# Feed-forward output products of a decoder trunk on 8 cores: from three split fp32r products to one plain fp32 product

## What was changed

The eleven output units of each feed-forward stage (22 of the 99) are no longer split. TensorE multiplies them as plain fp32, four matmuls for a unit where twelve fp32r ones stood, from the whole `h`, which now has room for all 22 hidden tiles; VectorE no longer makes `h_hi` and `h_lo` in these stages. The slots of the leading parts are dealt among the 77 units that are still split, the counters follow, and the bounds up to which VectorE takes splits in the last two rounds are set anew. The mixer's and the short convolution's output units stay as they were.

```diff
+PLAIN_GROUPS = tuple(range(NQ))
+PLAIN = {ffn_out_units(l)[i] for l in range(DEPTH) for i in PLAIN_GROUPS}
...
-RAW_SLOT, HI_SLOT = slots_of(RING, RING_LATE, 2), slots_of(HI, HI_LATE, HI)
+RAW_SLOT = slots_of(RING, RING_LATE, 2, list(range(N_UNITS)))
+HI_SLOT = slots_of(HI, HI_LATE, HI, [n for n in range(N_UNITS) if n not in PLAIN])
...
-        h = sb("h", [P, 2, 2, NT])
+        h = sb("h", [P, NF, NT])
...
-        act_g, c_gate = sb("act_g", [P, 2, 2, NT]), sb("c_gate", [P, 2, 2, NT])
+        c_gate = sb("c_gate", [P, 2, 2, NT], F32, at[0])
+        act_g = sb("act_g", [P, 2, 2, NT])
...
         def wait_split(e, n):
 
-            e.wait_ge(lo_made, n + 1)
+            if n in PLAIN:
+                e.wait_ge(loaded[RAW_SLOT[n]], 16 * turn_of(RAW_SLOT, n))
+            else:
+                e.wait_ge(lo_made, splits_up_to(n))
...
+            def project_plain(un, kk, norm):
+
+                wait_split(e, un)
+                w = raw(un).rearrange("p (k c) -> p k c", k=2)
+                for i in range(2):
+                    for f in range(2):
+                        mm = e.matmul(ps[0:NT, ACCUM[i], :], h[:, kk + f, :], w[:, f, i * HALF:(i + 1) * HALF], start=kk + f == 0, stop=kk + f == NF - 1)
+                    if kk + 2 == NF:
+                        mm.then_inc(out_done, 1)
+                if kk + 2 < NF:
+                    mm.then_inc(unit_used, 1)
...
                     if i >= LAG:
-                        e.wait_ge(h_ready, H_FIRST[l] + i - LAG + 1)
-                        project(un, h_hi, h_lo, 2 * (i - LAG), NF, norm + 1)
+                        g = GROUP[l] + i - LAG
+                        if plain_group[g]:
+                            e.wait_ge(sem("h_whole"), g + 1)
+                            project_plain(un, 2 * (i - LAG), norm + 1)
+                        else:
+                            e.wait_ge(h_ready, N_MIXOUT + h_splits(g))
+                            project(un, h_hi, h_lo, 2 * (i - LAG), NF, norm + 1)
...
@@ scalar and vector, split_to
+                    if n in PLAIN:
+                        continue
...
@@ vector, ffn
-                    if i < NQ:
-                        split_to(U_FFN[l] + 2 * i + max(0, i - LAG) + 1 + AHEAD + {NQ - 2: 1, NQ - 1: -2}.get(i, 0))
+                    split_to(U_FFN[l] + (2 * i + max(0, i - LAG) + 1 + AHEAD if i < NQ - 2 else 3 * NQ + min(0, i - NQ)))
...
@@ vector, hidden
-                if n >= 2:
-                    e.wait_ge(h_ready, N_MIXOUT + n - 1)
-                e.tensor_tensor(h[:, n % 2, :, :], u[:, i % 3, 0:2, :], act_g[:, i % 2, :, :], ALU.mult).then_inc(sem("h_whole"), 1)
-                parts_of_h(n, i)
+                e.tensor_tensor(h[:, 2 * i:2 * i + 2, :], u[:, i % 3, 0:2, :], act_g[:, i % 2, :, :], ALU.mult).then_inc(sem("h_whole"), 1)
+                if not plain_group[n]:
+                    parts_of_h(n, i)
```

More of the change, by code:

```diff
@@ L84, with ffn_out_units, slots_of, splits_up_to @@
 N_UNITS = U_FFN[1] + 3 * NQ
-def slots_of(few, many, again):
-    first = U_FFN[0]
+def ffn_out_units(l):
+    at, out = U_FFN[l], []
+    for i in range(NQ + LAG):
+        at += 2 * (i < NQ)
+        if i >= LAG:
+            out.append(at)
+            at += 1
+    return out
+PLAIN_GROUPS = tuple(range(NQ))
+PLAIN = {ffn_out_units(l)[i] for l in range(DEPTH) for i in PLAIN_GROUPS}
+def slots_of(few, many, again, units):
+    first = sum(n < U_FFN[0] for n in units)
     old = [(first + i) % few for i in range(few)]
     late = old[:again] + list(range(few, many)) + old[again:]
-    return [n % few for n in range(first)] + [late[(n - first) % many] for n in range(first, N_UNITS)]
+    return {n: m % few if m < first else late[(m - first) % many] for m, n in enumerate(units)}
 def unit_before(slots, n):
-    return next((m for m in range(n - 1, -1, -1) if slots[m] == slots[n]), None)
+    return next((m for m in range(n - 1, -1, -1) if m in slots and slots[m] == slots[n]), None)
 def turn_of(slots, n):
-    return slots[:n + 1].count(slots[n])
-RAW_SLOT, HI_SLOT = slots_of(RING, RING_LATE, 2), slots_of(HI, HI_LATE, HI)
+    return sum(slots[m] == slots[n] for m in slots if m <= n)
+RAW_SLOT = slots_of(RING, RING_LATE, 2, list(range(N_UNITS)))
+HI_SLOT = slots_of(HI, HI_LATE, HI, [n for n in range(N_UNITS) if n not in PLAIN])
+def splits_up_to(n):
+    return sum(m <= n for m in HI_SLOT)
 def columns(sizes):
@@ L403, in build, with h_splits @@
         h_ready, out_done, x_ready = sem("h_ready"), sem("out_done"), sem("x_ready")
-        H_FIRST = {"mix": 0, 0: N_MIXOUT, "sc": N_MIXOUT + NQ, 1: N_MIXOUT + NQ + N_GROUPS}
+        plain_group = [i in PLAIN_GROUPS for i in range(NQ)]
+        plain_group = plain_group + [False] * N_GROUPS + plain_group
+        def h_splits(g):
+            return plain_group[:g + 1].count(False)
         GROUP = {0: 0, "sc": NQ, 1: NQ + N_GROUPS}
@@ L419, in bank_free @@
             elif NQ <= g < NQ + N_GROUPS:
-                e.wait_ge(h_ready, H_FIRST["sc"] + g - NQ + 1)
+                e.wait_ge(h_ready, N_MIXOUT + h_splits(g))
             else:
@@ L838, in rows_of @@
                         if first:
-                            e.wait_ge(hi_made, un + half + 1)
+                            e.wait_ge(hi_made, splits_up_to(un + half))
                             e.wait_ge(sem("x_hi_made"), 2 * norm + half + 1)
@@ L906, in _ @@
                 if j >= SC_LAG:
-                    e.wait_ge(h_ready, H_FIRST["sc"] + j - SC_LAG + 1)
+                    e.wait_ge(h_ready, N_MIXOUT + h_splits(GROUP["sc"] + j - SC_LAG))
                     project(un, h_hi, h_lo, 2 * (j - SC_LAG), KD, 2)
@@ L1136, in split_to @@
                     at_split[0] += 1
-                    e.wait_ge(hi_made, n + 1)
+                    if n in PLAIN:
+                        continue
+                    e.wait_ge(hi_made, splits_up_to(n))
                     e.tensor_tensor(low(n), raw(n), lead_of(n).bitcast(F32), ALU.subtract).then_inc(lo_made, 1)
@@ L1446, in hidden @@
                 e.wait_ge(sem("silu_made"), NQ * l + i + 1)
-                if n >= 2:
-                    e.wait_ge(h_ready, N_MIXOUT + n - 1)
-                e.tensor_tensor(h[:, n % 2, :, :], u[:, i % 3, 0:2, :], act_g[:, i % 2, :, :], ALU.mult).then_inc(sem("h_whole"), 1)
-                parts_of_h(n, i)
+                e.tensor_tensor(h[:, 2 * i:2 * i + 2, :], u[:, i % 3, 0:2, :], act_g[:, i % 2, :, :], ALU.mult).then_inc(sem("h_whole"), 1)
+                if not plain_group[n]:
+                    parts_of_h(n, i)
             def parts_of_h(n, i):
+                t = slice(2 * i, 2 * i + 2)
                 e.wait_ge(sem("h_whole"), n + 1)
-                e.tensor_copy(h_hi[:, 2 * i:2 * i + 2, :], h[:, n % 2, :, :]).then_inc(sem("h_hi_made"), 1)
-                e.wait_ge(sem("h_hi_made"), n + 1)
-                e.tensor_tensor(h_lo[:, 2 * i:2 * i + 2, :], h[:, n % 2, :, :], h_hi[:, 2 * i:2 * i + 2, :].bitcast(F32), ALU.subtract).then_inc(h_ready, 1)
+                e.tensor_copy(h_hi[:, t, :], h[:, t, :]).then_inc(sem("h_hi_made"), 1)
+                e.wait_ge(sem("h_hi_made"), h_splits(n))
+                e.tensor_tensor(h_lo[:, t, :], h[:, t, :], h_hi[:, t, :].bitcast(F32), ALU.subtract).then_inc(h_ready, 1)
             norm(0, U_FFN[0] - 1)
@@ L1480, in _ @@
                 link(ins)
-                e.wait_ge(h_ready, N_MIXOUT + g - 1)
-                e.tensor_tensor(h[:, g % 2, :, :], t[:, 0:2, :], b[:, 0:2, :], ALU.mult).then_inc(sem("h_whole"), 1)
+                e.tensor_tensor(h[:, 2 * j:2 * j + 2, :], t[:, 0:2, :], b[:, 0:2, :], ALU.mult).then_inc(sem("h_whole"), 1)
                 parts_of_h(g, j)
```

## The computation

```python
def conv_ffn(x, s_ffn, w_in, w_dw, b_dw, w_out):
    u = x @ w_in                                   # 1024 -> 2*2816
    c, s_ffn = causal_dwconv(u, s_ffn, w_dw, b_dw) # width 3
    a, g = jnp.split(c, 2, axis=-1)
    return (jax.nn.silu(g) * a) @ w_out, s_ffn     # 2816 -> 1024

x = layer_norm(ALPHA * x + h, ...)                 # after the mixer
h, sf = conv_ffn(x, ...)
x = layer_norm(ALPHA * x + h, ...)                 # after the stage
```

## The kernel as it stood

| quantity | value |
|---|---|
| time, median of 3 runs | 466.03 us (465.99 to 467.0) |
| the profiled execution's own time | 467.83 us |
| its span on the slowest core, core 7 | 466.0 us |
| spans of the 8 cores | 458.7 to 466.0 us |
| busy over the span: TensorE, VectorE, ScalarE | 421.5, 371.7, 276.8 us |
| subtraction that makes the low part of a unit | 2.3 us each on VectorE |
| DMA | 114.62 MB, mean 246 GB/s |

### One profiled run, no edit

One profiled execution on the slowest core, in us unless ns is written; L12 is line 12 of the kernel. 1 busy time (PEld: TensorE's weight loads), 2 busy tenths in 40 slices (PEclk: granted clock), 3 DMA queues, 4 the chain that ended last, 5 costly groups with the idle time before them and its releaser, 6 DMA issues.

```text
span 466.0 us, 6493 instructions; the slowest of 8 cores (458.7 to 466.0 us)
## 1 busy us (share of the span) xinstructions
PE 421.5 (90%) x2466; PEld 312.3 (67%) x2466; DVE 371.7 (80%) x661; ACT 276.8 (59%) x342; POOL 28.3 (6%) x40
## 2 busy tenths in 40 slices
PE   8899498999999998999999969899978999999963
PEld 7769497999999966566555535577744666655531
DVE  2448694753760578999999997989999999999985
ACT  3537630312531565798878875478544997987920
POOL 4005200000132000100000000000000000000000
PEclk9969798999999998999999997899998999999978
DMA  7999500222601999999999999799995999999200
GB/s 150 321 333 328 203 2 1 90 92 91 207 1 54 347 304 334 352 321 325 342 347 335 346 344 337 246 319 322 342 363 188 307 331 335 351 346 362 85 10 23
DMA packets 17713, 114.62 MB, mean 246 GB/s; under 512 B 2189, under 2 KB 2453, under 8 KB 5010
## 3 DMA queue, kind: packets, MB, share of 16 engines
q1 hardware_dynamic: 16306, 109.94, 70.3%
q0 software_dynamic: 1376, 4.26, 2.9%
HBM read 112.35 MB, written 1.84 MB: 245 GB/s over the span
## 4 chain that ended last, share of the span: by engine, by line
PE 49%; DVE 38%; ACT 5%; issue 3%; DMA 3%; SPq 1%; DVEq 0%; ACTq 0%
DVE w_lo L1138 15%; PE ps L587 14%; PE ps L589 13%; PE ps L588 13%; DVE late_lo L1138 7%; DMA w_raw<-w_units 3%; ACT w_hi L933 2%; DVE x_tok L1406 1%; DVE xn L1402 1%; DVE ln_stats L1394 1%; DVE xn L1393 1%; DVE u L1440 1%; PE ps L842 1%; SPq L491 1%; DVE u L1436 1%
## 5 line engine op out<-in xcount | busy, mean ns | idle before, releaser
L1138 DVE TENSOR_TENSOR w_lo<-w_raw,w_hi 128x2048 fp32r<-128x2048 f32 x58 | 131.4, 2296 | 22.4 <-ACT w_hi L933 22.3
L933 ACT ACTIVATE w_hi<-w_raw 128x2048 fp32r<-128x2048 f32 x58 | 108.6, 1913 | 6.7 <-DMA w_raw<-w_units 6.7
L587 PE MATMUL ps<-w_hi,xp_hi 128*128 128x256 f32 (+1 forms) x280 | 85.1, 304 | 1.5 <-DVE w_lo L1153 1.5
L588 PE MATMUL ps<-w_hi,xp_lo 128*128 128x256 f32 (+1 forms) x280 | 81.6, 291 | 0.0
L589 PE MATMUL ps<-w_lo,xp_hi 128*128 128x256 f32 (+1 forms) x280 | 81.5, 291 | 0.0
L587 PE MATMUL ps<-w_hi,x_hi 128*72 128x512 f32 (+1 forms) x156 | 58.7, 376 | 0.7 <-DVE late_lo L1138 0.7
L588 PE MATMUL ps<-w_hi,x_lo 128*72 128x512 f32 (+1 forms) x156 | 58.6, 376 | 0.0
L587 PEld LDWEIGHTS ps<-w_hi,xp_hi 128*128 128x128 f32 (+1 forms) x280 | 53.3, 190 | 6.1 <-issue 3.5
L589 PE MATMUL ps<-w_lo,x_hi 128*72 128x512 f32 (+1 forms) x148 | 55.6, 375 | 0.0
L588 PEld LDWEIGHTS ps<-w_hi,xp_lo 128*128 128x128 f32 (+1 forms) x280 | 53.6, 191 | 0.0
L589 PEld LDWEIGHTS ps<-w_lo,xp_hi 128*128 128x128 f32 (+1 forms) x280 | 53.4, 191 | 0.0
(11 more groups left out here) (253 smaller groups left out, 708.2 us busy)
## 6 DMA issues: line engine op xcount, KB each, us to landing
w_raw<-w_units SPq DMA_DIRECT2D x72, 1024.0 KB, 10.7
late_raw<-w_units SPq DMA_DIRECT2D x27, 1024.0 KB, 11.8
rows<-ln_rows POOLq DMA_DIRECT2D x8, 288.0 KB, 7.7
xp_raw<-x_slots SPq DMA_DIRECT2D x4, 512.0 KB, 9.7
w_raw<-w_units SPq DMA_DIRECT2D x2, 512.0 KB, 10.5
tabs<-tabs_in SPq DMA_DIRECT2D x1, 817.0 KB, 17.0
ret_new<-f_r POOLq DMA_DIRECT2D x1, 768.0 KB, 10.8
ss_r<-ret_in SPq DMA_DIRECT2D x1, 512.0 KB, 24.7
```

The lines of the kernel that those rows point to most:

```text
L587: e.matmul(out, hi, wh, start=start, stop=False)
L588: e.matmul(out, lo, wh, start=False, stop=False)
L933: e.activation(lead_of(n), raw(n), ACT.Copy).then_inc(hi_made, 1)
L1138: e.tensor_tensor(low(n), raw(n), lead_of(n).bitcast(F32), ALU.subtract).then_inc(lo_made, 1)
```

## Timing with the edit

The kernel now needs 1.0% less time.

| kernel | time | ratio to before, 95% interval |
|---|---|---|
| before | 466.03 us (465.99 to 467.0, 3 runs) | |
| changed | 461.61 us (461.27 to 462.29, 4 runs) | 0.990, 0.988 to 0.992 |

A fourth run of before, of 486.27 us, lies in a slower state of the chip and is left out. The change makes the kernel 1.0% faster, 4.6 us. From the page of the changed kernel: spans, busy time, chain of waits, and one of the groups of plain matmuls.

The account below looks back on a forecast made before the run. VectorE was taken to set the pace of steady feed-forward rounds, with TensorE the limit after the change. Ends saving 8.2 us less rounds costing 4.3 us gave about 4 us: 462.0 us, range 457.5 to 467.0.

Parts of the forecast that it names:

- a saving at the end of each feed-forward stage: Eighth output unit to LayerNorm: without splits, 12.9 us in place of 16.9 us; 8.2 us saved in both stages.
- a cost in the rounds before it: Seven feed-forward rounds per stage: a round takes 9.3 us, about 0.2 us more; about 4.3 us lost in both stages.
- TensorE would become the limit: Steady feed-forward rounds: VectorE falls from setting the 9.14 us pace to about 6.4 us; TensorE then needs 9.3 us.
- The case in which a plain matmul takes well over 0.89 us: Feed-forward stages: weight loads show, rounds take 9.8 us, tails save only 6 us; about 471 us; slower given 0.18.
- The clock: Stage end: after idling 4.14 us TensorE works at 0.43 us a matmul; without splits, units run at full clock.

## Looking back

### Why the prediction was right, and where its reasons were incomplete

The prediction said 462.0 us (457.5 to 467.0); 461.61 us was measured. It had two terms, a saving at the end of each feed-forward stage and a cost in the rounds before it, and both had the right sign. A round is two split units of the input projection and one output unit, and VectorE makes a hidden group for it; the end is the stretch from the eighth output unit to the LayerNorm.

- **The main cause: the end of each feed-forward stage.** Before the change VectorE made four low parts in one block of 8.9 us ahead of a hidden group that TensorE was waiting for. TensorE idled 4.14 us, and then ran its next twelve matmuls at half clock. The prediction put the end at 12.9 us in place of 16.9 us; it became 12.56 us, in both stages and on all eight cores. The ends give 8.7 us together, where 8.2 us were forecast. With only the last four output units of each stage plain, the ends took 12.7 and 12.6 us, the rounds kept their pace, 0.5 us in each stage apart, and the kernel took 0.980 of the time of before (0.975 to 0.985), 9.2 us less. With only the first seven plain it took 0.995. So the gain comes from the plain units at the end.

- **The cost: dearer rounds.** The prediction held that TensorE would become the limit, which it did: in a round it is busy for all of the 9.23 us, and VectorE for 6.69 us. A plain unit takes 3.44 us, 0.64 us more than the 2.80 us of a split one, and the seven rounds of both stages lose 3.2 us. Steady rounds lose only 0.1 us each (9.14 to 9.23 us); over two thirds of the loss lies in the first one to three rounds of a stage, which took 8.6 to 8.9 us before, some of them without a wait for VectorE. The forecast of 4.3 us was 1.1 us too large: it put a plain unit at 3.55 us, from two records of 0.44 us for each matmul, and the round at 9.3 us, while such a record measures 0.43 us. The case in which a plain matmul takes well over 0.89 us and the kernel 471 us fell with this: it measures 0.86 us.

- **The sum.** The forecast was 8.2 - 4.3, about 4 us; by stages it is 8.7 - 3.2 = 5.5 us, of which 4.6 us arrive in the time. Both terms were off in the same direction, and a loss outside the stages, which the prediction did not have, brought the time back near the forecast: that it came within 0.4 us is in part luck. Of this loss 0.3 us is the later second half of the last LayerNorm, which has to wait for a plain half unit of 1.72 us. The stretch from the first stage's end to the second mixer's end was 57.2 us against 56.2 us in the median of the cores; 0.3 us of that has the same cause. Cores differ in this stretch by up to 1.4 us in both kernels, depending on whether TensorE's clock fell in the LayerNorm (in the 4 us that begin 8 us after the stage's end it was 0.71 on core 2 with the change, 1.00 on the same core before). No run isolates that, so it stays open whether the change has part in it.

- **What the prediction left out.** It put the whole saving of the ends down to the splits that are gone. Almost half of it needs no plain matmul: with every unit split and the low parts merely spread between the hidden groups of the last rounds, the ends shrink by 4.0 us and the kernel takes 0.993 of the time (0.991 to 0.996). Taking the low parts out gives the other 4.7 us, as two idle stretches of 1.7 us remain in the second end otherwise. It also made no difference between early and late output units. With the first seven of a stage plain and the last four split, the rounds lost 3.0 us and the kernel took 0.995 of the time (0.992 to 0.997), no better than with the spread alone. Fourteen of the 22 plain units of the change therefore cost time: with the last four of each stage alone the rounds are 4.2 us shorter than in the changed kernel.

- **The clock** was read rightly as a consequence. With eight filler matmuls in the idle stretch of the kernel before, TensorE kept full clock, but the last hidden group came no earlier, and the kernel took 0.996 of the time (0.992 to 0.999), 2.1 us less. The late hidden groups are the cause, and the clock comes behind them.

### What to carry to other kernels

When two engines are close to each other in a loop, taking work from the slower one buys nothing in the loop if it costs the other more than the gap between them: here a plain unit costs TensorE 0.64 us, and the gap was 0.57 us (a round of 9.14 us at VectorE's pace, 8.57 us at TensorE's). Look instead at where the loop ends and the backlog of the first engine is exposed, and make the trade there alone. Work that only prepares later steps should not stand in one block ahead of a result that another engine is already waiting for. Put a number on both parts of such a change apart: here the cheap one, an order, gave almost half.

### What the runs showed that was not expected

**Plain fp32 costs 1.23 times three fp32r products, per product.** A plain matmul of 72 x 512 is written as two records and takes 0.86 us (3.44 us for four); three fp32r matmuls take 0.70 us (2.80 us for twelve). One fp32r matmul takes 0.23 us, so it has about 0.02 us beside the 0.215 us that are a quarter of a plain one. "FP8 and Floating Point Precision" of the Trainium skill, in "TensorE Precision Notes", counts four passes through the array for true fp32. "TensorE: Matmul & The Clock Gate" of the Trainium skill, in "Wait — 56ns, not 53.3ns?", gives 215.7 ns from start to start for 512 columns at full clock. Four of these would be 0.86 us, an estimate; the trace agrees. For the fp32r matmul the trace has 0.23 us, more than that 215.7 ns, and the measurement decides.

**Late loads can lengthen the end of the first stage.** In the kernel with only the new spread, core 1 shows ScalarE waiting for loads near the end of the first stage:

```profile
267.46 1.92 ACT L982 ACTIVATE w_hi<-late_raw 128x2048 fp32r<-128x2048 f32 x1 [1.09 <-DMA late_raw<-w_units]
270.32 1.92 ACT L982 ACTIVATE w_hi<-late_raw 128x2048 fp32r<-128x2048 f32 x1 [0.95 <-DMA late_raw<-w_units]
273.56 1.91 ACT L982 ACTIVATE w_hi<-w_raw 128x2048 fp32r<-128x2048 f32 x1 [1.32 <-DMA w_raw<-w_units]
275.38 0.67 ACT L1122 ACTIVATE u_tok<-ps,tabs 72x512 f32<-72x512 f32 x1
276.16 1.29 ACT L1143 ACTIVATE u<-ps,vecs 128x72 f32<-128x72 f32 x4
```

ScalarE takes these in the order of the program, so the copy of rows and the activation that TensorE and VectorE need stand behind a split whose data has not landed. That end took 17.9 us on core 1, against 14.5 us on the quickest core. A faster VectorE is not needed for it: with every unit split, the low parts in their old order and only the fillers added, core 0 also took 17.9 us. With only the last four output units plain, ScalarE on core 2 waits for a unit of the next stage ahead of an activation, and TensorE for the hidden group that needs it:

```profile
274.93 1.91 ACT L982 ACTIVATE w_hi<-w_raw 128x2048 fp32r<-128x2048 f32 x1 [4.10 <-DMA w_raw<-w_units]
...
277.52 3.65 PE L830 MATMUL ps<-late_raw,h 128*72 128x512 f32 x8 [1.51 <-DVE h L1497]
```

That end took 14.3 us. The changed kernel has 12.55 to 12.56 us on all cores in both stages. Why the loads come later in some of the kernels and cores was not tested.
